# A two-block mixer kernel: first feed-forward sums copied, attention's bias transfers spread over weight blocks

**Trace summary.** The page is one execution under the profiler, slowest core; times in us unless marked ns, Lnnn a source line. Parts: engine busy times, 40 slices in busy tenths (PEclk is TensorE's granted clock), DMA queues, the critical chain, the costliest instruction groups (busy, mean ns, idle before and its releaser), DMA issues. The chain is left out here.

```text
span 2617.3 us, 30359 instructions
## 1 busy us (share of the span) xinstructions
PE 2266.3 (87%) x11615; PEld 1762.5 (67%) x11615; DVE 1094.8 (42%) x1749; ACT 761.1 (29%) x1195; POOL 884.0 (34%) x789
## 2 busy tenths in 40 slices
PE   6999878888868998999996988799997997399994
PEld 4888757777656877788884655688885886344442
DVE  3122356766743145433345554365664435301112
ACT  4333233333314224222214444222122223011110
POOL 3333156565524452444421102334432533000001
PEclk8999889989979998999997999799998998599998
DMA  5323023222114413333314312111101423779994
GB/s 168 89 73 83 18 80 86 73 55 60 46 23 105 113 57 129 113 96 96 96 48 92 65 46 77 29 29 25 21 9 48 118 65 123 295 283 418 419 418 190
DMA packets 284280, 292.95 MB, mean 112 GB/s; under 512 B 77712, under 2 KB 247952, under 8 KB 274512
## 3 DMA queue, kind: packets, MB, share of 16 engines
q1 hardware_dynamic: 272056, 240.58, 29.8%
q10 hardware_dynamic: 6816, 31.46, 2.9%
q0 software_dynamic: 5280, 19.18, 2.1%
HBM read 318.33 MB, written 23.17 MB: 130 GB/s over the span
## 5 line engine op out<-in xcount | busy, mean ns | idle before, releaser
L2244 PE MATMUL moe_bank<-ex_wgu,Y 128*64 128x512 f32 x768 | 172.2, 600 | 3.5 <-DMA ex_wgu<-in_w_up_e 1.9
L667 PE MATMUL gdn_bank<-hh,gdn_ws 128*128 128x512 f32 x256 | 118.7, 464 | 31.1 <-ACT gdn_rn L1165 23.9
L2244 PEld LDWEIGHTS moe_bank<-ex_wgu,Y 128*64 128x64 f32 x768 | 66.2, 139 | 104.1 <-issue 104.1
L2216 POOL DMA_INDIRECT hT<-token_rows,rows x24 | 22.8, 951 | 336.0 <-PE moe_bank L2229 233.1
L667 PE MATMUL m_bank<-hh,m_wgs 128*128 128x512 f32 x256 | 101.4, 396 | 18.1 <-POOL m_wgs L1449 18.1
L1449 POOL TENSOR_TENSOR m_wgs<-hT,m_wgs 128x1024 fp32r<-128x1024 f32 x32 | 80.7, 2526 | 92.3 <-ACT m_wgs L1488 92.2
L1542 DVE TENSOR_TENSOR X<-X,m_bank 128x512 f32<-128x512 f32 x32 | 22.0, 687 | 207.5 <-PE m_bank L669 207.5
L846 POOL TENSOR_TENSOR gdn_ws<-gdn_wr,gdn_ws 128x1024 fp32r<-128x1024 f32 x30 | 71.2, 2374 | 110.0 <-ACT gdn_ws L1116 110.0
L668 PE MATMUL gdn_bank<-hl,gdn_ws 128*128 128x512 f32 x256 | 105.6, 413 | 0.0
L667 PE MATMUL ff_bank<-ff_wds,ff_hes 128*128 128x512 f32 x256 | 100.7, 393 | 4.9 <-DVE Y L1932 4.9
L669 PE MATMUL gdn_bank<-hh,gdn_ws 128*128 128x512 f32 x256 | 104.9, 410 | 0.0
(11 more groups left out here) (568 smaller groups left out, 6145.5 us busy)
## 6 DMA issues: line engine op xcount, KB each, us to landing
ex_wgu<-in_w_gate_e SPq DMA_DIRECT2D x42, 1024.0 KB, 16.9
ex_wgu<-in_w_up_e SPq DMA_DIRECT2D x42, 1024.0 KB, 19.8
ex_wd<-in_w_down_e SPq DMA_DIRECT2D x42, 1024.0 KB, 22.1
Y<-in_w_in SPq DMA_DIRECT2D x48, 512.0 KB, 4.0
hT<-in_w_in SPq DMA_DIRECT2D x34, 512.0 KB, 4.2
wu<-in_w_ff SPq DMA_DIRECT2D x16, 1024.0 KB, 11.8
ff_wd<-in_w_ff SPq DMA_DIRECT2D x16, 1024.0 KB
gdn_wr<-in_w_in SPq DMA_DIRECT2D x30, 512.0 KB, 4.0
```

The costliest lines, as they stand in the source:

```text
L667: pe.matmul(bank, left(0, l), right(0, r), start=(start and n == 0), stop=False)
L2216: pool.indirect_dma_start(hg[:, j, :], None, rows_dram, bass.IndirectOffsetOnAxis(rows[:, pair_of[q]:pair_of[q] + 1], 0)).then_inc(h_in[j] ...
L2244: ins = pe.matmul(bank[2 + j][half, :], hgT[:, j, k, half], w[:, e, k], start=(k == 0), stop=(k == KT - 1))
```

**Timings so far.**

| what | value |
|---|---|
| median of 3 runs | 2625.03 us (2622.63 to 2628.09) |
| the profiled execution, its time and its span | 2619.55 us, 2617.3 us |
| TensorE busy, mean granted clock | 2266.3 us (87%), 0.928 |
| VectorE, ScalarE, GpSimd busy | 42%, 29%, 34% |
| TensorE's waits for GpSimd's remainders of `wqk`, 19 to 130 us | 7.0 us in 3 waits, the longest 5.9 |
| TensorE's wait for VectorE's `Y`, feed-forward | 4.9 us, once |
| granted clock, 50 to 56, 56 to 60, 60 to 64, 64 to 68 us | 0.78, 0.50, 0.97, 1.00 |
| landing of a 512 KB weight block, 19 to 110 us | 3.9 / 4.0 / 7.5 us (least, median, most) |
| landing of a 576 KB bias transfer | 6.1 / 7.5 / 9.3 us |
| next work of VectorE after the clearing of `Y` | 1032.49 us |

**Reference program.**

```python
# attention of the first layer: 3 groups of 4 heads, dilations 1, 4, 16
logits = einsum('brnqhc,brnkhc->brnhqk', qr, kw) * (hd ** -0.5) + bias   # bias from rel_bias[bucket(key - query)]
logits = where(mask, logits, -1e30)
p = exp(logits - logsumexp(logits))
o = einsum('brnhqk,brnkhc->brnqhc', p, vw)
...
# feed-forward of the first layer, w_ff1 1024x4096, w_ff2 4096x1024
h2 = rmsnorm(x, ln_mlp_pre)
f = square(relu(h2 @ w_ff1))
f = f @ w_ff2
x = x + rmsnorm(f, ln_mlp_post)
```

**Patch.** The first group of the feed-forward copies its eight bank results into `Y`, and the clearing of `Y` and its semaphore are gone. In attention the line store comes one block later, behind the remainder of block 4, and the four bias transfers are issued one each after the remainders of blocks 5 to 8. ScalarE rounds block 1 after three of the eight parts of the input, where it did so after all eight.

```diff
-                if r == 3:
+                if r == 4:
                     pool.wait_ge(s.lines_ready, 3)
                     pool.dma_start(lines_dram, lines).then_inc(s.lines_out, 16)
-                    pool.wait_ge(s.lines_out, 16)
-                    for h in range(DHG):
-                        src = bass.AP(tensor=lines_dram.tensor, offset=lines_dram.offset + h * LINES * LW,
-                                      ap=[[1, P], [LW, LINES], [1, P]])
-                        pool.dma_start(bias[:, h], src).then_inc(s.toep, 16)
+                if 5 <= r < 5 + DHG:
+                    if r == 5:
+                        pool.wait_ge(s.lines_out, 16)
+                    h = r - 5
+                    src = bass.AP(tensor=lines_dram.tensor, offset=lines_dram.offset + h * LINES * LW,
+                                  ap=[[1, P], [LW, LINES], [1, P]])
+                    pool.dma_start(bias[:, h], src).then_inc(s.toep, 16)
...
             for k in range(KT):
                 act.activation(hh[:, k, :].rearrange("p (s l) -> p s l", s=SIG), hview[:, k], ACT.Copy).then_inc(s.h_h, 1)
-            high(1)
+                if k == 2:
+                    high(1)
...
             dve.sem_inc(s.added, 4)
-            dve.memset(G.Y[:], 0.0).then_inc(s.zero, 1)
-            dve.wait_ge(s.zero, 1)
...
                     dve.wait_ge(s.down, (i * 2 + j) * 8 + (o + 1))
+                    if isinstance(i, int) and i == 0 and j == 0:
+                        dve.tensor_copy(y, bank[4 + o % 4][:, :]).then_inc(s.added, 1)
+                        continue
                     if o == 0:
                         dve.wait_ge(s.added, (i * 2 + j) * 8 + 4)
                     dve.tensor_tensor(y, y, bank[4 + o % 4][:, :], ALU.add).then_inc(s.added, 1)
```

More of the change, by code:

```diff
@@ L1768, in ffn_phase @@
 def ffn_phase(nc, G, groups, view_up, view_down, hh, hl, wu, wus0, gains, gain_rows):
-    with Phase(nc, "ff", "up_in down_in up_h up_l down_h down_l up relu square he_h he_l down added zero gain_in") as ph:
+    with Phase(nc, "ff", "up_in down_in up_h up_l down_h down_l up relu square he_h he_l down added gain_in") as ph:
         s = ph.s
```

**Effect.** The edit hardly moved the run time (-0.24%).

The changed kernel takes 2619.9 us (median of 11 runs, 2615.45 to 2622.97) against 2626.66 us for the kernel before in the same comparison: a ratio of 0.9976, 95% interval 0.9966 to 0.9985. By the ratio that is 6.3 us less, between 3.9 and 8.9 us; the two medians differ by 6.8 us. The forecast was 7.6 us less.

A forecast was written before the change was run, and what follows sets the result against it. In attention's first head, load, rounding, remainder and matmuls run in series, with TensorE waiting for GpSimd's late remainder. 7.8 + 1.1 - 1.3 = 7.6 us less gives 2617.4 us, between 2613 and 2622.5 in 8 cases of 10.

The forecast's parts named there:

- The wait before the fourth product goes, with its low clock: Attention's first head: forming GpSimd's remainder ahead of the line store removes TensorE's 5.9 us wait and 1.9 us of low clock, 7.8 us.
- A new wait of 1.3 us before the sixth product: Attention's first head: the sixth product's block is ready near 62.4 us, TensorE wants it at about 61.1; 1.3 us charged.
- Bias transfers among the weight loads could bring three long waits: Attention, strongest way to a slower kernel: three loads land in 7.5 us instead of 4.0, costing 16 us, ending at 2633 us.
- Rounding the second block early saves 1.1 us: Attention's first head: splitting after three of eight input parts removes waits of 0.81 and 0.31 us; VectorE mostly hides ScalarE's delay.
- Copying the first sums and not clearing is worth nothing: Feed-forward: the 3.47 us memset goes but nothing waited for it, and a copy costs as much as an addition; 0 counted.

**Why the forecast came near, and which step of it was wrong.**

The kernel became 6.3 us faster (ratio 0.9976, 0.9966 to 0.9985) where 7.6 us was forecast. The main cause is the order and the spacing of GpSimd's work in attention's first step. Before, GpSimd issued the four bias transfers ahead of the remainder that the fourth product needs, and TensorE waited 5.88 us for it and then ran at a granted clock of 0.50 from 56 to 60 us. With only this part changed, the remainder first and the transfers one by one behind later blocks, the kernel took 9.5 us less (ratio 0.9964, 0.9952 to 0.9976). The early rounding of the second block took some of that back: alone it cost 3.2 us.

That the total came so near is in part luck. In the profiles the stretch from the second product to the seventh gained 7.4 us where 6.8 was forecast, and the first product lost 2.7 us where 0.8 was to be saved; that makes 4.7 us. The timed 6.3 us lies nearer to the forecast than its own trace does.

- *The wait before the fourth product goes, with its low clock: 7.8 us.* Right. It is gone in the trace after, and the clock stays at 1.00. From the second product on to the seventh the kernel after needs 34.4 us where it needed 41.9: 7.4 us less. The forecast for this stretch was 7.8 + 0.3 - 1.3 = 6.8 us. One reading was off: the granted clock was 0.50 for the first part of that product only and 0.97 from 60 to 64 us; the 1.9 us was taken from the product's whole length and holds.
- *A new wait of 1.3 us before the sixth product, as its block has less slack.* Right: it is 1.20 us. The chain was as told: ScalarE waited for the load of that block, GpSimd's remainder ended behind it at about 65 us. Both that and TensorE's arrival came some 2.5 us later than forecast, as the first product ended later, so their difference held.
- *Bias transfers among the weight loads could bring three long waits, 16 us.* That did not happen: the slowest weight load took 5.3 us, and with GpSimd's part alone 7.0 us for a load that TensorE did not wait for. But it is near. With all four transfers issued together one block later, and nothing else changed, a wait of 5.56 us stood before the sixth product, the clock fell there, and the time was that of the kernel before (ratio 1.0001, 0.9992 to 1.001). Moving the transfers without spreading them only moves the wait.
- *Rounding the second block early saves 1.1 us, the waits of 0.8 us before the second product and 0.3 before the sixth, since VectorE hides ScalarE's 1.06 us.* Wrong, and this is the step that failed. The wait before the second product did go, and the one before the sixth did not (it is the 1.20 us above). The distance from the first product to the second grew from 9.07 to 11.78 us. This edit alone made the kernel 3.2 us slower (ratio 1.0012, 1.0003 to 1.0021). The forecast asked who waits for ScalarE and did not ask what a GpSimd instruction, begun 5 us earlier, would run beside. It ran beside VectorE's subtractions for the first product: two of them took 3.1 us in place of 1.1, TensorE waited 1.06 and 1.41 us inside the product, and it stayed at the low clock a little longer: 13 matmuls at a spacing of 0.43 us before it fell to 0.23, against 12 before. With the early rounding alone the clock rose sooner, but the second wait was 2.06 us and the granted clock was 0.71 in the mean of the 4 us around it. With GpSimd's second remainder held back until VectorE was done, and ScalarE's early rounding kept, both long subtractions and both waits vanished and the kernel was 10.5 us faster than before (ratio 0.9960, 0.9946 to 0.9974). That settles it between ScalarE's order and GpSimd's company.
- *Copying the first sums and not clearing is worth nothing.* The trace agrees: VectorE idled there, four copies take 2.48 us as four additions did (2.47), and the phase lasts 358.3 us after 358.0. The timed difference of this edit alone was 2.6 us less, with an interval that reaches from 5.3 us to none; no part of the trace shows it.

VectorE's subtraction has two inputs in SBUF, and GpSimd's reads SBUF as well. The Trainium skill, "SBUF — State Buffer", section "Who interferes with whom", says that a VectorE instruction with two inputs in SBUF contends with a GpSimd instruction that reads SBUF, that the port pair the two share is "an exclusive lock", and that the order of issue decides which of them blocks. The trace agrees: GpSimd began at 24.95 us and took 2.45, VectorE began at 25.1 and ended at 28.2, about 0.8 us behind GpSimd's end. In the kernel before it was the other way round, at little cost: GpSimd's remainder of 29.84 us, begun just behind VectorE's last subtraction (29.8 to 30.9 us), took 3.27 us where others take 2.4.

What stays open: the profiles put 4.7 us of the 6.3 into attention's first step. The rest lies inside the interval, and single profiled executions scatter by several us in the later phases, through the granted clock; it wasn't traced further. The two attention parts alone (9.5 less and 3.2 more) add up to the measured 6.3; with the 2.6 us of the feed-forward part it would be 8.9. Both lie within the interval of 3.9 to 8.9 us, so the times don't tell whether the feed-forward part gave anything.

**What to carry to other kernels.**

When an instruction is moved earlier on GpSimd, look at what VectorE does in that stretch, and whether it is on TensorE's path; here a remainder of 2.4 us cost a VectorE subtraction that started just behind it 2 us. Try GpSimd's arithmetic behind such a run of VectorE work, even if its input is ready: here that removed both waits. And when a block of DMA issues stands ahead of urgent work, moving the block whole may only shift the wait to the next load (a wait of 5.56 us here): spread the issues, one behind each urgent piece.

**What the runs showed of the hardware that was not expected.**

- VectorE and GpSimd cost each other time by turns: a VectorE subtraction of 128x512 took 3.1 us in place of 1.1 when it began just behind a GpSimd subtraction of 2.4 us, and GpSimd's took 3.3 us in place of 2.4 when it began just behind VectorE's.
- The clock after the small line products differs from execution to execution. TensorE was busy throughout the twelve matmuls from 32 partitions, and yet the granted clock was 0.50 from 44 to 46 us behind them in the profile of before. They are followed by the third product, which took 7.0 us from first to last matmul in the profile of before, but 8.1 us with the feed-forward edit alone, whose code is the same up to there, and, with other code ahead of it, 5.4 us with the early rounding alone, where the granted clock was 1.00 from 40 to 52 us and no low spell followed the line products at all. The wait before the fourth product made up for it: 5.88, 4.71 and 7.49 us, so that from the third product's first matmul to the fourth's it was 13.2 us in all three. Where the next product waits for something else, time gained by a faster clock turns into waiting.
- Behind the wait of 5.56 us before the sixth product the granted clock was 0.50 (68 to 72 us). Waits of 0.95 to 1.20 us at the same place, with full clock ahead of them, had no low clock behind them: the sixth product took 5.3 us.
